# Two blocks in one kernel: attention factors and four modulation parts turned by transposes in place of products

## The diff under test

The factors of both attentions are turned by `transpose` in place of a product with the identity. Parts 0, 1, 4 and 5 of the modulation are transposed, eight blocks of 128 x 128 into two PSUM banks, and VectorE sums each block along its rows; parts 2 and 3 keep the product by ones. Three semaphore waits keep the banks from being written before they are read.

```diff
 # TensorE, na_factors
-                    last = pe.matmul(G[:, 1, (hp + 1) % 2, a * P:(a + 1) * P], rbn[:, 2 * a:2 * a + 2, :], ident[:, :],
-                                     start=True, stop=True)
+                    last = pe.transpose(G[:, 1, (hp + 1) % 2, a * P:(a + 1) * P],
+                                        rbn[:, 2 * a:2 * a + 2, :].rearrange("p a d -> p (a d)"), ident[:, :])
 # TensorE, ffn_out
                     if name == "ffn_out" and c in (3, 5):
-                        mod_part((c - 3) // 2, ada_acc[(c - 3) // 2])
+                        mod_turned((c - 3) // 2, ada_acc[(c - 3) // 2], B4[:, 2:4, :])
...
                         if half == 1 and x == 0:
+                            if name == "ffn_out2":
+                                pe.wait_ge(s["mod_read"], 4)
                             product(G[:, t % 2, 1:2], n % RING, blocks[:4], yhi, ylo, HW, HW, last=False)
                             if name == "ffn_out":
                                 pe.wait_ge(s["ada_used"], KD * 3)
+                                pe.wait_ge(s["mod_read"], 2)
                                 for k in range(4):
                                     mod_chunk(2, ada_acc[2], k)
                             sum_half(norm, 0)
...
+            def mod_turned(part, acc, banks):
+
+                pe.wait_ge(s["ada_used"], KD * (part + 1))
+                if part == 1:
+                    pe.wait_ge(s["mod_read"], 1)
+                for k in range(KD):
+                    last = pe.transpose(banks[:, k // 4, (k % 4) * P:(k % 4 + 1) * P], acc[:, k * P:(k + 1) * P], ident[:, :])
+                last.then_inc(s["mod_ps"], 1)
+
             def mod_chunk(part, acc, k):
 
-                last = pe.matmul(B4[:, 2 if part < 2 else 3, KD * part + k:KD * part + k + 1],
+                last = pe.matmul(B4[:, 3, KD * part + k:KD * part + k + 1],
                                  acc[:, k * P:(k + 1) * P], ones[:, 0:1], start=True, stop=True)
 # TensorE, second block
                 if i == 3:
-                    mod_part(4, ada_acc[4])
+                    mod_turned(4, ada_acc[4], G[:, :, 1, :])
...
                 if i == 1:
 
+                    pe.wait_ge(s["mod_read"], 3)
                     for f in range(4):
                         last = pe.transpose(G[:, 0, 1, 8 * f:8 * f + 8], wi2T[64:72, f * P:(f + 1) * P], ident[64:72, 64:72])
 # TensorE, factors2
-                    last = pe.matmul(B4[:, 2 + (b + 1) % 2, m * P:(m + 1) * P],
-                                     rbc[:, 2 * m:2 * m + 2, :], ident[:, :], start=True, stop=True)
+                    last = pe.transpose(B4[:, 2 + (b + 1) % 2, m * P:(m + 1) * P],
+                                        rbc[:, 2 * m:2 * m + 2, :].rearrange("p a d -> p (a d)"), ident[:, :])
...
-            mod_part(5, ada_sum)
+            mod_turned(5, ada_sum, G[:, :, 1, :])
 # VectorE
+            def mod_sums(part, banks):
+
+                dve.wait_ge(s["mod_ps"], part + 1)
+                for x in range(2):
+                    last = dve.tensor_reduce(mod[:, KD * part + 4 * x:KD * part + 4 * x + 4],
+                                             banks[:, x, :].rearrange("p (k m) -> p k m", k=4), AX.X, ALU.add)
+                last.then_inc(s["mod_read"], 1)
+
             x = 0
             for k in range(1, KD):
                 while x < ada_by(3 * k + 5):
...
                     x += 1
                 if k < KD - 1:
                     add_square("ffn_post", k)
-            dve.wait_ge(s["mod_ps"], 2)
-            link(dve.tensor_tensor(mod[:, 0:16], B4[:, 2, 0:16], v("b_ada", 0, 16), ALU.add))
+                if k in (4, 6):
+                    mod_sums(k // 2 - 2, B4[:, 2:4, :])
+            dve.wait_ge(s["mod_read"], 2)
+            link(dve.tensor_tensor(mod[:, 0:16], mod[:, 0:16], v("b_ada", 0, 16), ALU.add))
...
                 if (j, k) == (2, 0):
-                    dve.wait_ge(s["mod_ps"], 5)
-                    link(dve.tensor_tensor(mod[:, 16:40], B4[:, 3, 16:40], v("b_ada", 16, 24), ALU.add))
+                    mod_sums(4, G[:, :, 1, :])
+                    dve.tensor_tensor(mod[:, 16:32], B4[:, 3, 16:32], v("b_ada", 16, 16), ALU.add)
+                    dve.wait_ge(s["mod_read"], 3)
+                    link(dve.tensor_tensor(mod[:, 32:40], mod[:, 32:40], v("b_ada", 32, 8), ALU.add))
...
-            dve.wait_ge(s["mod_ps"], 6)
-            dve.tensor_tensor(mod[:, 40:48], B4[:, 3, 40:48], v("b_ada", 40, 8), ALU.add).then_inc(s["modv_done"], 1)
+            mod_sums(5, G[:, :, 1, :])
+            dve.wait_ge(s["mod_read"], 4)
+            dve.tensor_tensor(mod[:, 40:48], mod[:, 40:48], v("b_ada", 40, 8), ALU.add).then_inc(s["modv_done"], 1)
```

## The program it belongs to

```python
p = jax.nn.softmax(s_all, axis=-1)          # first block, neighbourhood attention
og = einsum(p_loc, v_rows) + einsum(p_meta, vm)

c_act = jax.nn.silu(c)                      # second block, c: (1, 1024)
mod = c_act @ w_ada + b_ada                 # w_ada: 1024 x 6144, six parts of 1024
sh_m, sc_m, g_m, sh_f, sc_f, g_f = jnp.split(mod, 6, axis=-1)
h = rmsnorm(x) * (1 + sc_m) + sh_m          # parts 0 and 1
...
p = jax.nn.softmax(s, axis=-1)              # DSA attention
out = einsum('bhtk,btkhd->bhtd', p, v_sel)
x = x + g_m * (merged @ w_out)              # part 2
h = rmsnorm(x) * (1 + sc_f) + sh_f          # parts 3 and 4
x = x + g_f * ((silu(a) * b) @ w_ffn_out)   # part 5
```

## Where the time went without the edit

| what | value |
|---|---|
| time, median of three runs | 1494.02 us |
| profiled execution, span | 1493.3 us |
| TensorE (PE) busy | 1465.3 us, 98% |
| TensorE weight loads (PEld) busy | 1253.8 us, 84% |
| VectorE (DVE) busy | 801.5 us, 54% |
| ScalarE (ACT) busy | 564.3 us, 38% |
| GpSimd (POOL) busy | 543.1 us, 36% |
| chain that ended last | PE 75%, DVE 6%, ACT 2%, issue 1% |

### Profiler output for the unedited kernel

The page is one execution under the profiler, slowest core; times in us unless marked ns, Lnnn a source line. Parts: engine busy times, 40 slices in busy tenths (PEclk is TensorE's granted clock), DMA queues, the critical chain, the costliest instruction groups (busy, mean ns, idle before and its releaser), DMA issues.

```text
span 1493.3 us, 21324 instructions
## 1 busy us (share of the span) xinstructions
PE 1465.3 (98%) x8972; PEld 1253.8 (84%) x8972; DVE 801.5 (54%) x1148; ACT 564.3 (38%) x892; POOL 543.1 (36%) x229
## 2 busy tenths in 40 slices
PE   9999998999999999999999999999999999999997
PEld 9988886999999999888788767677787888888887
DVE  6832645346666666444799689862453343431113
ACT  6432334453222223222623373455444332333221
POOL 3421111224344443543244333323434443544442
PEclk9999999999999999999999999999999999999999
DMA  7210221113232224875223222212223333322332
GB/s 258 86 58 29 70 70 43 60 54 100 85 99 86 94 91 175 284 267 206 92 91 99 75 71 75 67 43 85 87 82 127 99 127 118 122 89 95 99 113 85
DMA packets 44830, 155.16 MB, mean 104 GB/s; under 512 B 4992, under 2 KB 7680, under 8 KB 44736
## 3 DMA queue, kind: packets, MB, share of 16 engines
q1 hardware_dynamic: 44080, 151.19, 30.2%
q10 hardware_dynamic: 656, 2.62, 0.5%
HBM read 151.56 MB, written 2.10 MB: 103 GB/s over the span
## 4 chain that ended last, share of the span: by engine, by line
PE 75%; DVE 6%; ACT 2%; issue 1%; DMA 0%; DVEq 0%; SPq 0%; ACTq 0%
PE G L491 70%; DVE scb L2212 1%; DVE small L2211 1%; PE B L1033 1%; PE B L1057 1%; PE B L1005 1%; DVE G L1723 1%; PE B L937 0%; PE G L1044 0%; DMA ada_in<-ada 0%; PE B L461 0%; DVE ulo L1731 0%; DVE S L2261 0%; DVE B L2257 0%; DVE scb L2214 0%
## 5 line engine op out<-in xcount | busy, mean ns | idle before, releaser
L419 POOL TENSOR_TENSOR wlo<-raw,whi 128x1024 fp32r<-128x1024 f32 x224 | 542.6, 2425 | 927.4 <-ACT whi L1150 927.4
L491 PE MATMUL G<-uhi,whi 128*128 128x258 f32 (+4 forms) x1908 | 532.0, 330 | 9.2 <-DVE ulo L1731 1.8
L491 PE MATMUL G<-ulo,whi 128*128 128x258 f32 (+4 forms) x1908 | 518.9, 323 | 0.0
L491 PE MATMUL G<-uhi,wlo 128*128 128x258 f32 (+4 forms) x1908 | 517.9, 323 | 0.0
L491 PEld LDWEIGHTS G<-uhi,whi 128*128 128x128 f32 x1908 | 319.9, 189 | 68.4 <-issue 29.3
L1150 ACT ACTIVATE whi<-raw 128x1024 fp32r<-128x1024 f32 x226 | 238.4, 1055 | 281.0 <-DMA raw<-wstream 168.7
L491 PEld LDWEIGHTS G<-uhi,wlo 128*128 128x128 f32 x1908 | 320.2, 189 | 28.9
L491 PEld LDWEIGHTS G<-ulo,whi 128*128 128x128 f32 x1908 | 319.9, 189 | 26.9
L491 PE MATMUL G<-yhi,whi 128*128 128x512 f32 (+1 forms) x396 | 146.9, 371 | 0.0
L491 PE MATMUL G<-ylo,whi 128*128 128x512 f32 (+1 forms) x396 | 146.3, 369 | 0.0
L491 PE MATMUL G<-yhi,wlo 128*128 128x512 f32 (+1 forms) x396 | 146.3, 369 | 0.0
(11 more groups left out here) (323 smaller groups left out, 1531.9 us busy)
## 6 DMA issues: line engine op xcount, KB each, us to landing
raw<-wstream SPq DMA_DIRECT2D x226, 512.0 KB, 3.4
ada_in<-ada SPq DMA_DIRECT2D x40, 512.0 KB, 5.7
ada_late<-ada SPq DMA_DIRECT2D x8, 512.0 KB, 3.8
h<-hT SPq DMA_DIRECT2D x8, 264.0 KB, 3.4
out<-res SPq DMA_DIRECT2D x8, 256.0 KB, 2.2
biasn<-bias SPq DMA_DIRECT2D x2, 960.0 KB, 7.8
biasn<-bias ACTq DMA_DIRECT2D x2, 960.0 KB, 4.7
scan_keep<-scanm SPq DMA_DIRECT2D x1, 528.0 KB, 6.7
```

Of the source, the lines that this page charges most:

```text
L419: pool.tensor_tensor(wlo[:, i, :], raw[:, i, :], whi[:, i, :].bitcast(F32), ALU.subtract)\
L491: ins = pe.matmul(dst[:, x, 0:xw], w[:, slot, b * P:(b + 1) * P], u[:, k, off + x0:off + x0 + xw], start=(first and i == 0 and j == 0), st ...
```

## On the chip

About level: a run takes 0.3% more time than it did.

The changed kernel took 1499.79 us (median of seven runs, 1498.19 to 1501.59), the kernel before 1495.73 us beside it (seven runs, 1493.29 to 1497.17). The ratio is 1.003, 95% interval 1.002 to 1.004: slower by about 4 us. The profiled execution spans 1498.1 us against 1493.3 us.

The account below looks back on a forecast made before the run. TensorE, 98% busy, was taken to bound the kernel. A loss of about 6 us against gains of 4.9 us made it about 1 us slower, called no change: 1495.0 us, range 1491.0 to 1498.5.

Parts of the forecast that it names:

- a loss of 6 us at modulation parts 0 and 1: Parts 0 and 1 share two banks: TensorE's wait and part 2's late products, perhaps 1 us back; about 6 us lost.
- 4.9 us gained elsewhere: Fewer TensorE passes: first attention about 2 us, second attention 1.3 us, modulation parts 4 and 5 1.6 us.
- TensorE waits some 6 us: Before part 1's transposes, until VectorE has summed part 0, at about 683.4 to 684.2 us; TensorE there at 678.12 us.
- The next tile starts 4.5 to 5 us later, both savings included: Tile after part 1: starts 4.5 to 5 us later than before, counting the wait and the savings of parts 0 and 1.
- The next tile itself costs nothing more: Tile after part 1: the prediction moved only its start and set down no extra time for its own work.
- Part 2's products wait for the sums of part 1: 2.2 us: Before the norm's sum: four products wait behind the last square; 1.3 us of sums and 0.9 us of products.
- A shorter landing of the last modulation block gives 1 us back: At the last modulation block: a shorter landing may give back 1 us of the loss.
- The forecast's way to slower: Stall bunches weight and modulation loads, costing 8.5 us; attentions return half: 1499.5 us. Chance of over 0.3% slower: 0.12.
- forecast 3.3: Both attentions' turned factors: first about 2 us over four groups, second 1.3 us over three of four.
- The forecast's saving of 0.45 us a group: Attention factors: each group turned by four transposes (0.44 us) instead of eight product passes (1.09 us) saves about 0.45 us.

## Looking back

### Why the prediction failed

The forecast was no change, 1495.0 us: a loss of 6 us at modulation parts 0 and 1 against 4.9 us gained elsewhere. Measured was 1499.79 us, slower. The mechanism was the right one; the loss was sized too small, because the work behind the wait was priced at TensorE's full clock.

**Main cause.** Turning parts 0 and 1 by transposes makes TensorE, which bounds the kernel, wait for VectorE. Both parts are transposed into the same two PSUM banks, so part 1 has to wait until VectorE has summed part 0, and VectorE's program had that sum behind the work on a modulation block that arrived at 676.99 us. TensorE stood idle 6.0 us before part 1, and its granted clock was 0.50 from there to about 686 us. With VectorE's sum of part 0 placed a step earlier, and all other work kept, the 6.0 us wait was gone and the kernel took 0.9977 of the time before in place of 1.003. With the sums of both parts a step earlier it was 0.9957.

**The loss, by the traces.** From the start of part 0's turn to the first products behind the norm's sum (TensorE's sum over the squares of the finished tiles), one profiled execution each:

| kernel | us | against before |
|---|---|---|
| before | 645.66 to 706.64: 60.98 | |
| changed | 643.03 to 713.02: 69.99 | +9.01 |
| changed, products that nobody reads filling the wait | 641.23 to 708.76: 67.53 | +6.55 |
| changed, sum of part 0 a step earlier | 642.78 to 703.23: 60.45 | -0.53 |
| changed, both sums a step earlier | 642.89 to 701.66: 58.77 | -2.21 |

The table ends where the 54 products behind the norm's sum begin. They took 6.42 us in four of these kernels and 7.93 us with the first sum alone earlier, where a wait of 1.4 us before part 2 was left and the clock fell to 0.50 behind it. So 1.5 us of what the second sum brought lie outside the table.

The prediction had 6 us for these 9.0. Its parts:

- *TensorE waits some 6 us.* Right: 6.0 us.
- *The next tile starts 4.5 to 5 us later, both savings included.* It was 5.4 us, counted from the start of part 0 (2.76 us later by the traces, with part 0 begun 2.63 us earlier). The step that failed: the transposes were priced at 0.11 us a pass, full clock. Behind the wait the granted clock was 0.50, and they took 1.94 us in place of 0.87.
- *The next tile itself costs nothing more* (no term was set down for it). It took 17.07 us in place of 15.46 at the same low clock. With products filling the wait the clock stayed at 1.00 and the tile took 15.35 us. Together the clock cost about 2.6 us: 1.07 + 1.61 against work at full clock, 0.85 + 1.72 against the kernel with the wait filled. This is the term that was missing.
- *Part 2's products wait for the sums of part 1: 2.2 us.* Right: from the tile's end to the norm's sum 12.42 us, before 10.21 us.
- *A shorter landing of the last modulation block gives 1 us back.* It did not: 6.37 us against 6.47 us. This is the second, smaller miss.

So the loss is 5.4 + 1.6 + 2.2 us, less 0.2 us that the norm's sum itself took less.

The forecast's way to slower, 1499.5 us, came close to the measured time by luck. It had the loads of weights and modulation blocks bunch, a loss of 8.5 us and half the gain of the attentions. The last block landed as fast as before, moving one sum alone turned the loss into a gain, and the attentions changed alone gave back what was forecast; what was missing was the clock.

That TensorE falls to 1.2 GHz after standing idle and returns to 2.4 GHz once busy is also what the Trainium skill says, in "TensorE: Matmul & The Clock Gate", section "What's actually happening"; the trace agrees, with 0.50 granted from 680 to 686 us behind a 6.0 us idle stretch.

**The gains, 4.9 us forecast.** They came about as sized, but not in every execution. The attentions alone made the kernel 0.9976 of before, about 3.6 us (interval 2.1 to 5.2, forecast 3.3). Parts 4 and 5 went from 1.68 to 0.87 us each, 1.6 us, with their sums in VectorE's slack. A group of factors dropped from 1.09 to 0.59 us in the second attention's chain, before and after:

```profile
1013.45 1.09 PE B L1067 x8
1019.59 0.59 PE B L1080 x4
```

The forecast's saving of 0.45 us a group is near these 0.50, though the two durations that it names, 1.09 and 0.44 us, differ by 0.65. That a turn should be a transpose and not a product is advised by the Trainium skill, "Perfetto Trace Analysis", section "Transposes"; for a group of factors the trace agrees, 1.09 against 0.59 us. The modulation parts gained on TensorE too, 1.68 against 0.87 us a part, but the transposed parts needed another engine's sum, and at parts 0 and 1 that cost more than the passes saved until it was moved.

**In the profiled executions** the account closes. At the first factors the changed kernel was 0.76 us later than before, by chance ahead of the change; at part 0 it was 2.63 us ahead. So the first attention's stretch gave 3.4 us, but some 1.5 us of that is the kernel before at half clock in this one execution (263 to 265 us: its last factors took 1.89 us, the 24 products behind them 3.65 us, 2.90 after). Then 9.01 us are lost. From there to part 5 it gains 0.69 us; part 4 alone is 0.81, so the second attention gave nothing, because its clock fell there. With both sums earlier that clock held, and the same stretch gave 1.5 us beside part 4. Part 5 gives 0.81 us. That makes 4.9 us, and the spans differ by 4.8 us.

### What to carry to other kernels

When work moves from a bounding engine to one with slack, look not at the slack but at the place in that engine's order: here 1.3 us of sums on an engine busy 54% held TensorE up for 6 us, because they stood behind the work on a block that arrived at 676.99 us. A buffer shared by two steps turns the reader's position into a wait; read it as early as the data is there. A stall of a busy TensorE can cost more than its length: here the 6.0 us were followed by work at half the clock, about 2.6 us more. Stalls of 1.4 to 2.3 us cost 1.5 us more in the same way in some executions and nothing in others.

### What the runs showed of the hardware that was not expected

Small stalls met the half clock in some executions and not in others. In the second attention TensorE waited once for 2.0 to 2.1 us in each of the five new kernels. In three profiled executions (the changed kernel, the one with the first sum earlier, the one with products filling the wait) the clock fell to 0.50 behind it and cost about 1.5 us, for instance 4.54 us in place of 2.99 for twelve instructions. In the other two it did not; the kernel before had waited 1.6 us there and kept its clock.

The same at part 2 and the norm's sum: behind a wait of 1.4 us (the first sum earlier) and one of 2.0 us (the attentions alone) the clock fell to 0.50 and cost about 1.5 us, behind waits of 2.1 us (the changed kernel) and 2.3 us (products filling the earlier wait) it stayed at 1.00. At the end of the first attention the kernel before fell to 0.50 between 263 and 265 us, and none of the five new kernels did, behind an idle time of the same 0.9 us. So the length of the last wait alone does not tell whether the clock falls; what else does was not tested. Differences of this size between single executions are not to be explained by an edit; which part of the attentions' 3.6 us is owed to it stays open.

The landing of the last modulation block varied as much: 5.08 us with the first sum earlier, 6.37 us in the changed kernel, 9.20 us with the attentions alone, and in that last execution it made TensorE wait 2.0 us at the norm's sum.
